# The second norm's modulation rows added on DVE during the projections

### What does this kernel compute?

```python
mod = silu(c) @ w_ada + b_ada                     # (1, 6*1024)
shift1, scale1, gate1, shift2, scale2, gate2 = split(mod, 6)
h = rms_norm(x, norm1_g) * (1 + scale1) + shift1
q, k, v, qi, ki, wi, u_pool, g_attn, g_pool = split_cols(h @ w_in)
# index scores from qi, ki, wi; the 128 best causal keys of each query are kept
attn = sparse_attention(rms(q), rms(k), v, top128(index_scores))
y_pool = multiscale_pool(u_pool) @ w_pool_br
merged = sigmoid(g_attn) * (attn @ w_attn_br) + sigmoid(g_pool) * y_pool
x = x + gate1 * (merged @ w_out)
h2 = rms_norm(x, norm2_g) * (1 + scale2) + shift2
x = x + gate2 * conv_ffn(h2)                      # up, causal conv of 3, silu gate, down
```

### Which lines change?

Vectors 3 and 4 get accumulators of their own (`macc_early`) and four load buffers (`ada_early`). Their rows are loaded by the SyncE queue among the first weight items and added on DVE: vector 3's in two halves around the low parts of the index queries, vector 4's two rows behind each of the four q chunks. Their column products follow the first and second u product, and the two `mod_vector` stand between the top-k rounds. Vector 2 is no longer loaded through `stage` nor added on POOL: it takes the place that vector 3 had on DVE, in the branch products, with all its rows ahead of the first out chunk's drain; its column product stands behind the first two out chunks. `ROW_TURN` gives the order of the vectors, 1, 3, 4, 2, 5. Four stage items fall away.

```diff
@@ -61,6 +61,7 @@
 ROW_LOADS = 11
+ROW_TURN = {1: 0, 3: 1, 4: 2, 2: 3, 5: 4}
...
@@ -165,10 +159,8 @@
         s.product(*name)
-    for n, name in enumerate(FILLERS):
+    for name in FILLERS:
         s.product(*name)
-        if n % 4 == 3:
-            s.mod(2, n // 4)
     for m in range(0, KD, 2):
@@ -310,6 +302,8 @@
+        ada_early = [arena(f"ada_early{n}", [P, 2, D], F32, (24, 36, 44, 52)[n]) for n in range(KD // 2)]
+        macc_early = [arena(f"macc_early{n}", [P, D], F32, (16, 20)[n]) for n in range(2)]
         ada_mid = [arena(f"ada_mid{n}", [P, 2, D], F32, (88, 56)[n]) for n in range(2)]
@@ -322,12 +316,17 @@
+        def column_bank(j):
+
+            return {1: OB, 4: PT[1]}.get(j, PT[0])
+
         def sem(name):
...
         wgrp_in = sem("wgrp_in")
+        ada_early_in = [sem(f"ada_early_in{q}") for q in range(KD // 2)]
         ada_mid_in = [sem(f"ada_mid_in{n}") for n in range(2)]
...
@@ -484,15 +482,8 @@
                 if n >= NSTAGE:
-                    kind, count = sch.last_use[n - NSTAGE]
-
-                    sp.wait_ge({"mod": mod_sum, "unit": low}[kind], count)
+                    sp.wait_ge(low, sch.last_use[n - NSTAGE][1])
                 slot = stage[:, n % NSTAGE, :]
-                if item[0] == "mod":
-                    _, j, q = item
-                    sp.dma_start(slot.rearrange("p (k n) -> p k n", k=2), ada[:, 2 * q:2 * q + 2, j * D:(j + 1) * D]
-                                 ).then_inc(stage_in[n % NSTAGE], 16)
-                    return
                 _, w, columns, k0, k1, chunks = item
@@ -540,7 +531,20 @@
                         load_first(q, j)
+            def load_early(j, q):
+                sp.wait_ge(mod_sum, KD if j == 3 else KD * ROW_TURN[3] + 2 * q + 2)
+                if j == 3 and q == 0:
+                    sp.wait_ge(mod_first, 1)
+                sp.dma_start(ada_early[q][:, :, :], ada[:, 2 * q:2 * q + 2, j * D:(j + 1) * D]
+                             ).then_inc(ada_early_in[q], 16)
+
             for n, item in enumerate(sch.items):
+                if n == NSTAGE:
+                    for q in range(KD // 2):
+                        load_early(3, q)
+                if n in (NSTAGE + 3, NSTAGE + 4):
+                    for q in (2 * (n - NSTAGE - 3), 2 * (n - NSTAGE - 3) + 1):
+                        load_early(4, q)
                 if item[:3] == ("w", "up", (3 * P, FF + 3 * P)):
@@ -627,25 +631,6 @@
                 low_parts(sch.unit[name] + 1)
-
-            def mod_rows(j, q):
-
-                item = sch.items.index(("mod", j, q))
-                await_item(pool, item)
-                if q == 0:
-                    pool.wait_ge(used, sch.unit["mg", KA - 2] + 1)
-                    pool.wait_ge(mod_col, j - 1)
-                for r in range(2):
-                    k = 2 * q + r
-                    row = stage[:, item % NSTAGE, r * D:(r + 1) * D]
-                    c_k = csil[:, k:k + 1].to_broadcast([P, D])
-                    pool.wait_ge(mod_sum, KD * (j - 1) + k)
-                    if k == 0:
-                        pool.tensor_tensor(macc[:, :], row, c_k, ALU.mult).then_inc(mod_sum, 1)
-                    else:
-                        pool.tensor_tensor(row, row, c_k, ALU.mult).then_inc(mod_term, 1)
-                        pool.wait_ge(mod_term, k)
-                        pool.tensor_tensor(macc[:, :], macc[:, :], row, ALU.add).then_inc(mod_sum, 1)
@@ -668,10 +653,6 @@
             k_low(3)
-            for n, name in enumerate(FILLERS):
-                through(name)
-                if n % 4 == 3:
-                    mod_rows(2, n // 4)
             for m in range(1, KD - 1):
...
@@ -915,14 +896,13 @@
-                j, q = divmod(n, KD // 2)
                 if n == 0:
...
                 if n >= 2:
-                    act.wait_ge(mod_sum, 2 * KD + 2 * (n - 1))
-                act.dma_start(ada_mid[n % 2][:, :, :], ada[:, 2 * q:2 * q + 2, (3 + j) * D:(4 + j) * D]
+                    act.wait_ge(mod_sum, KD * ROW_TURN[2] + 2 * (n - 1))
+                act.dma_start(ada_mid[n % 2][:, :, :], ada[:, 2 * n:2 * n + 2, 2 * D:3 * D]
                               ).then_inc(ada_mid_in[n % 2], 16)
@@ -951,8 +931,6 @@
                 me.did(act.activation(sqsum[:, :] if m == 0 else sq2[:, m % 2, :], xT[:, m, :], ACT.Square), x2_sq)
-                if m < 4:
-                    load_mid(m + 4)
                 if m == KD - 2:
@@ -1023,27 +1001,28 @@
                 elif j in (3, 4):
-                    n = (j - 3) * (KD // 2) + q
                     if r == 0:
-                        dve.wait_ge(ada_mid_in[n % 2], 16 * (n // 2 + 1))
-                    row = ada_mid[n % 2][:, r, :]
-                elif j == 5:
+                        dve.wait_ge(ada_early_in[q], 16 * (j - 2))
+                    row = ada_early[q][:, r, :]
+                elif j == 2:
+                    if r == 0:
+                        dve.wait_ge(ada_mid_in[q % 2], 16 * (q // 2 + 1))
+                    row = ada_mid[q % 2][:, r, :]
+                else:
                     if r == 0:
...
                     row = ada_last[q][:, r, :]
+                acc = macc_early[j - 3] if j in (3, 4) else macc
+                if k == 0:
+                    if j == 2:
+                        dve.wait_ge(used, sch.unit["mg", KA - 2] + 1)
+                    if j == 5:
+                        dve.wait_ge(mod_col, ROW_TURN[2] + 1)
+                    me.did(dve.tensor_scalar(acc[:, :], row, csil[:, 0:1], None, ALU.mult), mod_sum)
                 else:
-                    item = sch.items.index(("mod", j, q))
-                    if r == 0:
-                        await_item(dve, item)
-                    row = stage[:, item % NSTAGE, r * D:(r + 1) * D]
-                if k == 0:
-                    if j > 1:
-                        dve.wait_ge(mod_col, j - 1)
-                    me.did(dve.tensor_scalar(macc[:, :], row, csil[:, 0:1], None, ALU.mult), mod_sum)
-                else:
-                    dve.wait_ge(mod_sum, KD * (j - 1) + k)
-                    me.did(dve.scalar_tensor_tensor(out=macc[:, :], in0=row, scalar=csil[:, k:k + 1],
-                                                    in1=macc[:, :], op0=ALU.mult, op1=ALU.add), mod_sum)
+                    dve.wait_ge(mod_sum, KD * ROW_TURN[j] + k)
+                    me.did(dve.scalar_tensor_tensor(out=acc[:, :], in0=row, scalar=csil[:, k:k + 1],
+                                                    in1=acc[:, :], op0=ALU.mult, op1=ALU.add), mod_sum)
@@ -1054,8 +1033,8 @@
                 else:
-                    dve.wait_ge(mod_col, j)
-                    src = (OB if j == 1 else PT[0])[:, MC:MC + KD]
+                    dve.wait_ge(mod_col, ROW_TURN[j] + 1)
+                    src = column_bank(j)[:, MC:MC + KD]
                 me.did(dve.tensor_tensor(mod[:, j * KD:(j + 1) * KD], src,
@@ -1109,6 +1088,8 @@
             norm(0, 0)
+            mod_rows(3, 0)
+            mod_rows(3, 1)
@@ -1116,6 +1097,8 @@
                 low_of(qiT[:, 1, m, :], bank(("qi", m))[:, :], qiT[:, 0, m, :], drained["dve"])
+            mod_rows(3, 2)
+            mod_rows(3, 3)
             dve.wait_ge(part_hi, 4)
@@ -1167,6 +1150,7 @@
                     index_sum(k)
+                mod_rows(4, n)
@@ -1204,8 +1188,10 @@
             pool_mean(0)
+            mod_vector(3)
             top_rounds(2)
             pool_mean(1)
+            mod_vector(4)
             top_rounds(2)
@@ -1280,7 +1266,6 @@
                            drained["dve"])
-            mod_vector(2)
@@ -1300,9 +1285,12 @@
                 if m in (1, 3):
-                    mod_rows(3, m // 2)
+                    mod_rows(2, m // 2)
             merged_low(KD - 1)
-            mod_rows(3, 2)
+            mod_rows(2, 2)
+            mod_rows(2, 3)
+            mod_vector(2)
+            me.settle()
@@ -1310,13 +1298,6 @@
                                                 op0=ALU.mult, op1=ALU.add), drained["dve"])
-                if m == 0:
-                    mod_rows(3, 3)
-                if m == 2:
-                    mod_vector(3)
-                if 2 <= m < 2 + KD // 2:
-                    mod_rows(4, m - 2)
-            mod_vector(4)
             dve.wait_ge(x2_sum, 2)
@@ -1453,14 +1434,14 @@
             def mod_columns(j):
-                pe.wait_ge(mod_sum, KD * j)
-                out_bank = OB if j == 1 else PT[0]
+                pe.wait_ge(mod_sum, KD * (ROW_TURN[j] + 1))
                 if j == 1:
                     pe.wait_ge(vecs, 1)
-                else:
-                    pe.wait_ge(mod_ok, j)
+                if j == 5:
+                    pe.wait_ge(mod_ok, ROW_TURN[2] + 2)
+                acc = macc_early[j - 3] if j in (3, 4) else macc
                 for k in range(KD):
-                    mm = pe.matmul(out_bank[:, MC + k:MC + k + 1], macc[:, k * P:(k + 1) * P], ones[:, 0:1],
```

(14 more changed lines are left out.)

### What does the profiler show before the change?

How to read it: one execution, slowest core, us unless ns; L and a number is a source line. 1 busy time by engine, 2 the same in 40 slices (tenths; PEclk the granted TensorE clock), 3 DMA queues, 4 the chain that set the end, 5 groups by cost and what they waited for, 6 DMA issues and landing times.

```text
span 771.7 us, 9535 instructions
## 1 busy us (share of the span) xinstructions
PE 747.6 (97%) x3618; PEld 603.4 (78%) x3618; DVE 377.5 (49%) x682; ACT 308.3 (40%) x496; POOL 357.6 (46%) x187
## 2 busy tenths in 40 slices
PE   4989999999989999999999999999999999999997
PEld 3367788787868788888777888888888888888886
DVE  2572499954756873558936344555343443000000
ACT  4234423437666653333235434343434343222121
POOL 1135368346656483455943444443444443444250
PEclk9979999999999999999999999999999999999999
DMA  8933113231043343546654333233323332233401
GB/s 327 371 112 110 55 54 89 77 107 30 28 164 110 110 149 125 183 144 199 220 216 131 108 110 107 69 98 110 95 72 107 110 95 74 79 107 96 130 21 55
DMA packets 94461, 91.72 MB, mean 119 GB/s; under 512 B 2003, under 2 KB 85711, under 8 KB 94415
## 3 DMA queue, kind: packets, MB, share of 16 engines
q1 hardware_dynamic: 92239, 82.71, 34.1%
q10 hardware_dynamic: 2176, 8.39, 3.2%
HBM read 89.00 MB, written 2.10 MB: 118 GB/s over the span
## 4 chain that ended last, share of the span: by engine, by line
PE 83%; DVE 9%; DMA 3%; SPq 2%; issue 1%; ACT 1%; ACTq 0%; DVEq 0%
PE bank L1373 48%; PE bank L1382 24%; DVE work L1156 2%; DVE top L1153 2%; PE bank L1404 2%; DMA ada<-in_w_ada_dram 2%; DVE macc L1045 2%; PE bank L1628 1%; PE bank L1607 1%; PE bank L1595 1%; PE bank L1463 1%; PE bank L1409 1%; SPq L514 1%; DMA ada_mid<-in_w_ada_dram 1%; PE bank L1518 1%
## 5 line engine op out<-in xcount | busy, mean ns | idle before, releaser
L589 POOL TENSOR_TENSOR wsplit<-stage,wsplit 128x1024 fp32r<-128x1024 f32 (+2 forms) x127 | 288.7, 2278 | 367.1 <-ACT wsplit L700 367.1
L1373 PE MATMUL bank<-hT,wsplit 128*128 128x512 f32 x1200 | 286.9, 391 | 0.0
L1373 PEld LDWEIGHTS bank<-hT,wsplit 128*128 128x128 f32 x1200 | 223.7, 188 | 46.5 <-issue 0.4
L700 ACT ACTIVATE wsplit<-stage 128x1024 fp32r<-128x1024 f32 (+2 forms) x127 | 125.6, 991 | 301.7 <-PE bank L1382 288.9
L1382 PE MATMUL bank<-hT,wsplit 128*128 128x512 f32 x600 | 149.9, 392 | 0.0
L1382 PEld LDWEIGHTS bank<-hT,wsplit 128*128 128x128 f32 x600 | 111.5, 188 | 23.7 <-issue 0.6
L1373 PE MATMUL bank<-guT,wsplit 128*128 128x512 f32 x352 | 84.0, 390 | 0.0
L1373 PEld LDWEIGHTS bank<-guT,wsplit 128*128 128x128 f32 x352 | 65.8, 188 | 13.6
L1335 DVE SCALAR_TENSOR_TENSOR yb<-bank,conv,yb 128x511 f32<-128x511 f32 (+1 forms) x44 | 33.0, 749 | 66.0 <-ACT yb L967 65.2
L1335 DVE SCALAR_TENSOR_TENSOR ya<-bank,conv,ya 128x511 f32<-128x511 f32 (+1 forms) x44 | 33.0, 749 | 60.1 <-ACT ya L967 59.4
L1360 DVE SCALAR_TENSOR_TENSOR xT<-bank,mod,xT 128x512 f32<-128x512 f32 x8 | 6.0, 751 | 111.5 <-PE bank L1382 111.5
(11 more groups left out here) (182 smaller groups left out, 814.2 us busy)
## 6 DMA issues: line engine op xcount, KB each, us to landing
stage<-in_w_up_dram SPq DMA_DIRECT2D x44, 512.0 KB, 5.1
stage<-in_w_in_dram SPq DMA_DIRECT2D x17, 1024.0 KB, 5.2
ada_mid<-in_w_ada_dram ACTq DMA_DIRECT2D x8, 1024.0 KB, 5.3
stage<-in_w_down_dram SPq DMA_DIRECT2D x8, 1024.0 KB, 5.3
ada<-in_w_ada_dram SPq DMA_DIRECT2D x7, 1024.0 KB, 12.3
stage<-in_w_ada_dram SPq DMA_DIRECT2D x4, 1024.0 KB, 5.2
stage<-in_w_out_dram SPq DMA_DIRECT2D x4, 1024.0 KB, 6.8
ada_last<-in_w_ada_dram SPq DMA_DIRECT2D x4, 1024.0 KB, 8.4
```

Source lines behind the costliest of these rows:

```text
L589: pool.tensor_tensor(unit_split(n, 1), unit_source(n), unit_split(n, 0).bitcast(F32), ALU.subtract).then_inc(low, 1)
L700: me.did(act.activation(unit_split(n, 0), unit_source(n), ACT.Copy), high)
L1373: pe.matmul(out_bank[:, :], hi[:, k, :], rhs[:, part, k0 + k, :], start=first and k == 0 and part == 0, stop=False)
```

### What were the times without the change?

| what | value |
|---|---|
| median of three runs | 775.0 us (772.53 to 775.78) |
| the profiled execution's own time, its span | 773.41 us, 771.7 us |
| TensorE busy | 747.6 us (97%) |
| DVE, ACT, POOL busy | 377.5, 308.3, 357.6 us |
| granted TensorE clock, mean | 0.993 |
| first round of top-k starts | 96.26 us |
| TensorE's wait for the low part of a value chunk (line 1539) | 0.8 us, once |
| `macc` rows on DVE from `ada_mid` (line 1045) | 14 of 2031 ns mean |

### What happened to the run time?

The edit cost 0.75% of the run time.

The changed kernel took 780.5 us (median of 10 runs, 777.21 to 781.34), the kernel before 773.9 us in the runs beside it (10 runs, 772.53 to 775.93). The ratio is 1.0075, with a 95% interval of 1.0059 to 1.0092: slower by 0.75%. The profiled execution took 781.31 us, with a span of 779.3 us against 771.7 us. The mean granted clock of TensorE fell from 0.993 to 0.982.

A forecast was written before the change was run, and what follows sets the result against it. TensorE was taken to bound the kernel nearly everywhere, busy 747.6 of 771.7 us, leaving only its gaps to win. Terms -1.5 - 0.7 + 0.3 + 2.7 = +0.8 us on 775.0 us gave about 775.5 us, range 772 to 779.5 us.

The forecast's parts named there:

- no change as the likeliest case: Whole kernel: time within 0.5% of the kernel before, chance 0.74; faster was given 0.10, slower 0.16.
- the price of the wait: Out projection, behind the first two out chunks: TensorE ready at 356.13 us, gate's rows near 359 us, new wait +2.7 us.
- Column products moved ahead of the top-k wait: Before the third value transpose: 3.3 us more DVE work and 3.9 us of TensorE work nearly cancel, +0.3 us.
- The gap at the end of the out projection: End of out projection: TensorE's gap, put down to waiting for the last modulation rows, goes, -1.5 us.
- Attention without POOL's rows: Attention: DVE runs somewhat better without POOL's row additions, and TensorE loses less, -0.7 us.
- The strongest way to slower: Rows against POOL at 2.3 us each, top-k chain 5 to 6 us later, gate's rows end at 361 us: about 780 us.

### Why was the prediction wrong?

The prediction was 775.5 us, with 772 to 779.5 us, no change as the likeliest case and a chance of 0.16 for slower. Its terms, -1.5 - 0.7 + 0.3 + 2.7 = +0.8 us on 775.0 us, give 775.8 us. Measured were 780.5 us against 773.9 us: slower by 6.6 us.

**The main cause.** The eight row additions of the gate now end just where TensorE is through with the first two out chunks, and TensorE waits for them 4.2 us; behind this idleness its clock stands at 1.2 GHz for ten microseconds, which costs another 4.6 us. With nothing changed but the gate's column product moved behind the third out chunk, the time went from 780.5 to 773.2 us. With the wait kept but filled with 18 matmuls that nobody reads it went to 777.4 us, so at least 3.1 us of the loss was the clock alone.

**The step that failed: the price of the wait.** The prediction saw the wait and its place, and put it at 2.7 us: rows from 353.0 to 359 us, TensorE ready at 356.1 us. It failed twice. First in size: it read 2.60 us for two of the rows and 4.61 us for the two that run against POOL, but these are 7.2 us and end at 360.2 us, a wait of 4.1 us. The end "near 359 us" does not follow from them. In the trace the four rows took 7.27 us and the wait was 4.2 us. Three of them ran in about 1.3 us each, the fourth took 3.25 us, because it began at 358.20 us, within a subtraction that POOL ran from 357.92 to 360.36 us. This case shows the two engines in each other's way: a row takes 1.28 us in the median and 3.24 us at most here, and this one ended 1.1 us after POOL did. The kernel before shows the same, one row of 3.31 us from 364.16 us beside a POOL subtraction that started at 363.45 us. The Trainium skill, "SBUF — State Buffer", section "Who interferes with whom", says that the port pair which VectorE and GpSimd share is an exclusive lock; the trace agrees, as the 1.1 us behind POOL's end are nearly the whole time of an undisturbed row, so that the row made little progress before it. Second, and more: the prediction counted the wait as idle time only and left out what the clock does behind it. In the trace TensorE stood from 357.3 to 361.5 us, the granted clock went from 1.00 to 0.50, the column product took 3.57 us instead of 1.84 and the next sixteen matmuls 6.66 instead of 3.79. The Trainium skill, "TensorE: Matmul & The Clock Gate", Part 1, tells of a gate that passes 1.2 GHz after idleness and 2.4 GHz under load, and the trace agrees on both levels. With the wait filled by 18 matmuls that nobody reads, the column product took 1.95 us. The trace of the kernel before could have warned: it has spare matmuls around the second norm, in a helper named `keep_clock`, and in its head, where TensorE waits for the first norm, the window from 40 to 60 us shows 0.78.

**Column products moved ahead of the top-k wait.** The prediction held that two column products (3.9 us), moved into the u products, and 3.3 us more of DVE work would both come before the value transposes and cancel, leaving TensorE's wait of 0.8 us for the low part of a value chunk as it was, and costing 0.3 us. The balance was better than that: the low part came 3.4 us later, TensorE was ready for it 5.6 us later (its start moved by 4.8 us, without the wait), 1.6 us of them by the clock, and the wait vanished. What it missed is again the clock. The first of the two stood right behind the column sums of squares, 2.9 us of matmuls with one or two moving columns, and the clock was at 0.50 in the window from 102 to 104 us; sixteen matmuls took 5.50 us instead of 3.93, 1.6 us. With the two column products one u chunk later each, the time fell from 780.5 to 778.0 us. The 0.9 us beyond the 1.6 us are not accounted for by this trace; executions of the changed kernel differ by up to 4.1 us, so it need not show the median one. The fall did not come in every execution: with only the gate's column product moved, the same row of matmuls was followed by full clock, so this second cause is likely and not shown beyond doubt.

**The gap at the end of the out projection.** Predicted as a gain of 1.5 us, because TensorE was idle for 1.51 us from 380 to 400 us and waited there for the last modulation rows. This was a misreading. Only 0.34 us of the idle time was the wait for the rows, and that is what was won; the other 0.43 and 0.74 us lie in the second norm, at 395.8 and 399.1 us, and the changed kernel still has them, 0.43 and 0.84 us at 403.4 and 406.8 us. That its window from 380 to 400 us shows 20.00 us busy says only that the norm has moved out of it.

**Attention without POOL's rows.** Predicted as a gain of 0.7 us. TensorE's idle time from 200 to 300 us went from 3.6 to 0.9 us: a wait of 1.3 us for ACT's `ypool` and four of 1.3 us together for DVE's `pT` are gone. But 1.4 us came back at the end of attention, where the first branch product now waits for the last head's low part. The gate's column product had stood exactly there, from 299.56 to 301.32 us, and hid this wait; taking it away saved only some 0.4 us on that spot. The net is 1.2 us of idle time less, so this term was right in sign and too small.

**The range.** The strongest way to slower was given 780 us, and the time came out there, but by another road: the index sums did not slip by 5 us (the first top-k step starts at 99.37 us instead of 96.26, the two added rows and little more), and the gate's rows did end at 361.4 us, as that case had it. Its price for them, again, was without the clock. That its 780 us are close to the 780.5 us measured is luck. With the four rows added up and the gap read as 0.34 us, the prediction's sum would have been -0.3 - 0.7 + 0.3 + 4.1 = +3.4 us; the rest is the clock. With what the traces show for each term, 0.3 us less at the end of the out projection, 1.2 less in attention, 0.8 less for the value wait, 8.8 more for the gate's wait and the clock behind it and 1.6 more for the fall of the clock behind the column sums, it is +8.1 us; measured were 7.6 us between the two profiled spans and 6.6 us between the medians.

What stays open: the lower clock is not a fixed price of a sequence. With the gate's column product behind the third out chunk and the other two column products one u chunk later, a column product and a wait of 1.05 us were followed by full clock and the kernel took 771.2 us; with only the gate's product moved, the same sequence was followed by 6 us at 0.50 to 0.59. Which executions see a fall is decided by something that these traces don't show. The Trainium skill, "TensorE: Matmul & The Clock Gate", Part 1, calls the number of matmuls at the lower clock at a kernel's start "run-variable"; here the falls in the middle of the kernel vary too, and the times of the kernel with only the gate's product moved, 770.1 to 776.8 us, spread with its mean granted clock.

### What carries over to other kernels?

Where TensorE is busy 97% of the time, a new wait of a few microseconds is not paid once: look up what the granted clock does behind a gap in the same trace, and add what the next matmuls lose at half speed. A matrix-vector product that sits in front of a wait is a free filler; when you move it, ask what it was hiding, and where it lands, don't put it ahead of data that is just being made, and be wary of a place behind another product of one or two columns, which was followed by the lower clock in two of three traces here. One further product between a producer and its consumer can hide the wait: here one line moved by one product was worth 7.3 us. And before a gap in a window is booked as a gain, look up each wait in it by name: work that comes later can also carry a gap out of the window.

### What did the runs show that was not expected?

- The clock fell behind matmuls and not only behind idleness: TensorE is counted busy for 2.00 of 2 us through 2.9 us of matmuls with one or two moving columns, and the windows from 100 us on show 0.80, 0.50 and 0.84. With 0.19 us of idle time before sixteen column products, the windows from 362 us on show 0.93, 0.50 and 0.72. It does not fall each time: with only the gate's product moved, the first of these rows of matmuls was followed by 1.00.
- The same kernel has executions on several steps of time that follow the mean granted clock: the changed one 777.2 and 777.6 us at 0.989, 779.6 to 781.0 us at 0.985, 781.3 us at 0.982. The kernel before stays within 772.2 to 775.9 us.
- An addition of rows on DVE that meets a POOL subtraction takes 3.25 us instead of 1.28 us, and the kernel before has one of 3.31 us; its mean of 2.0 us over fourteen rows hides a spread from 1.27 to 3.31 us.
